# Attention masks added by TensorE, K's norm folded into the exponential's scale, and input tiles held behind K's weights

### What is the reference?

```python
h = rmsnorm(x, g_mix)
z = h @ w_in                       # retention q/k/v/gate, 3 attention groups' q/k/v, 2 gates
ret_branch = (silu(rg) * rmsnorm(retention_chunkwise(rq, rk, rv))) @ w_ret_out
aq = rmsnorm(aq, q_gain)           # per head, 128 values; the same for ak
aq, ak = rotate(aq), rotate(ak)    # rotary, halves of 64
for window, dilation in ((128, 1), (512, 4), (2048, 16)):
    s = q @ k.T * 128 ** -0.5      # own block of 128 keys and the one before
    s = where(0 <= dist <= 128, s, -inf)
    o, lse = softmax(s) @ v, logsumexp(s)
att_branch = merge(os, lses) @ w_att_out
x = x + (gate_r * ret_branch + gate_a * att_branch) @ w_o
x = x + square(relu(rmsnorm(x) @ w_up)) @ w_down
x = x + sigmoid(rmsnorm(x) @ w_pg) * (p @ w_pp)
```

### What does the change do?

Three parts. (1) SyncE waits for K's weight before it issues the load of tile 2 of x, and later weight loads are issued one tile later. (2) In the group with dilation 16, K isn't scaled by its norm: GpSimd's sum goes straight to `qkf` in bf16, and the norm (with 128 ** -0.5 in it) is the per-partition scale of the exponential, which is therefore done in eight pieces of 128 columns rather than two of 512. (3) In the group with dilation 1 the mask is added to the scores in PSUM, by a matmul of the identity with a tile of 0 and -1e30 ahead of the scores; the multiplications by the mask are gone, and `U` and what follows are planned 1.1 us earlier. Beside that the first retention product `rz` goes ahead of the first gate product.

```diff
@@ -161,11 +161,15 @@
                         ev += self.item(n, e)
                         n += 1
                         s = e + LAG + 1.6
-                        ev += [(s, "S", q), (s + 0.5, "ex", q), (s + 1.8, "mk", q), (s + 4.5, "U", q), (s + 5.1, "ut", q)]
+                        ev += [(s, "S", q), (s + 0.5, "ex", q), (s + (4.5 if g else 3.4), "U", q), (s + (5.1 if g else 4.0), "ut", q)]
+                        if g:
+                            ev += [(s + 1.8, "mk", q)]
+                        if q == 2 * NT - 3:
+                            ev += [(s + 3.0, "am", 0)]
                         if g == 1:
                             ev += [(s - 5.0, "ut_in", q)]
                         if g == 0:
-                            ev += [(s - (14.0 if j == 0 else 7.5), "mg_in", j), (s + 5.6, "ob", j), (s + 9.5, "ob_tr", j), (s + 9.9, "ob_cp", j)]
+                            ev += [(s - (14.0 if j == 0 else 7.5), "mg_in", j), (s + 4.5, "ob", j), (s + 8.4, "ob_tr", j), (s + 8.8, "ob_cp", j)]
                         q += 1
                         at += STEP_OWN
                     else:
@@ -239,11 +243,13 @@
     done = {}
     for c in range(32):
+        if c == 0:
+            add("rz", 0, 1.8)
         if not (c % 8 == 1):
-            ev.append((at + (7.7 if c == 0 else 1.8), "sg", c))
+            ev.append((at + (5.9 if c == 0 else 1.8), "sg", c))
             add("gz", c, 3.6)
         if c == 0:
-            add("rz", 0, 4.4)
+            at += 2.6
         elif c % 8 == 0:
             add("rz", c, 1.8)
         if c % 8 == 0:
...
@@ -683,6 +694,20 @@
 def by_act(n):
     return ATT.is_k(n) and ATT.steps[ATT.item_step[n]]["g"] == 0
+KS = (2,)
+def raw_k(n):
+    return ATT.is_k(n) and ATT.steps[ATT.item_step[n]]["g"] in KS
+def scaled(n):
+    return len([m for m in range(n + 1) if not raw_k(m)])
 def mask_of(k, q):
@@ -873,7 +898,10 @@
                 pe.wait_ge(k.r_sil, 2 * NT)
             head_proj(k.pz[2], st, k.wV).then_inc(k.b_v, 1)
         if what == "tr":
-            pe.wait_ge(k.b_sc, i + 1)
+            if raw_k(i):
+                pe.wait_ge(k.b_add, i + 1)
+            else:
+                pe.wait_ge(k.b_sc, scaled(i))
             pe.wait_ge(*pt_copied(k, PT_BEFORE[(what, i)]))
             transposes(k.pt[:], k.qkf[i % 4][:], 4).then_inc(k.b_tr, 1)
         if what == "S":
@@ -884,21 +912,31 @@
             for pr in range(2):
                 if i >= 1:
                     pe.wait_ge(k.b_E, 2 * (i - 1) + pr + 1)
+                added = i >= 2 * NT
+                if added:
+                    if i == 2 * NT:
+                        pe.wait_ge(k.c_am, 2)
+                    am = k.am[:, 256:512] if i == 2 * NT else k.am[:, 0:256]
+                    pe.matmul(k.ps[pr][:], k.ident[:], am.unsqueeze(1).to_broadcast([128, 2, 256]), start=True, stop=False)
                 for hh in range(2):
                     h = 2 * pr + hh
                     for kk in range(2):
                         c0 = (hh * 2 + kk) * 128
                         ins = pe.matmul(k.ps[pr][:, c0:c0 + 128], k.kst[(m - 1 + kk) % KR][:, h * 128:(h + 1) * 128],
-                                        k.qT[i % 3][:, h * 128:(h + 1) * 128], start=True, stop=True)
+                                        k.qT[i % 3][:, h * 128:(h + 1) * 128], start=not added, stop=not added or c0 == 384)
                 ins.then_inc(k.b_S, 1)
         if what == "U":
             m = step_of(i)
             pe.wait_ge(k.b_vc, m + 1)
             if i == 0:
-                pe.wait_ge(k.c_memset, 3)
+                pe.wait_ge(k.c_memset, 4)
                 pe.wait_ge(k.r_rb, 4 * NT)
             for pr in range(2):
-                pe.wait_ge((k.b_P0, k.b_P1)[pr], i + 1)
+                if i < 2 * NT:
+                    pe.wait_ge((k.b_P0, k.b_P1)[pr], i + 1)
+                else:
+                    pe.wait_ge(k.b_E, 2 * i + pr + 1)
                 if i >= 1:
                     pe.wait_ge(k.b_ut, 2 * (i - 1) + pr + 1)
                 for hh in range(2):
@@ -1147,12 +1185,17 @@
             ins.then_inc(k.b_sq, 1)
         if what == "ln":
             act.wait_ge(k.b_sq, i + 1)
-            act.activation(out=k.ln4[i % 3][:], in_=k.ss4[i % 3][:], func=AF.Ln, bias=k.epsc[:, 0:1],
-                           scale=1.0 / 128).then_inc(k.b_ln, 1)
+            is_k, m = raw_k(i), ATT.item_step[i]
+            act.activation(out=k.ln4[i % 3][:], in_=k.ss4[i % 3][:], func=AF.Ln, bias=(k.epsk if is_k else k.epsc)[:, 0:1],
+                           scale=1.0 if is_k else 1.0 / 128).then_inc(k.b_ln, 1)
             act.wait_ge(k.b_ln, i + 1)
-            if i >= 3:
-                act.wait_ge(k.b_sc, i - 2)
-            act.activation(out=k.rs4[i % 3][:], in_=k.ln4[i % 3][:], func=AF.Exp, scale=-0.5).then_inc(k.b_rs, 1)
+            if not is_k and i >= 3:
+                prev = [n for n in range(i - 3, -1, -3) if not raw_k(n)]
+                if prev:
+                    act.wait_ge(k.b_sc, scaled(prev[0]))
+            act.activation(out=(k.rsK[m % KR] if is_k else k.rs4[i % 3])[:], in_=k.ln4[i % 3][:], func=AF.Exp,
+                           scale=-0.5).then_inc(k.b_rs, 1)
         if what == "cp" and by_act(i):
             m = ATT.item_step[i]
             act.wait_ge(k.b_tr, i + 1)
@@ -1175,8 +1218,19 @@
                 act.wait_ge(k.b_S, 2 * i + pr + 1)
                 if i >= 3:
                     act.wait_ge(k.b_U, 2 * (i - 3) + pr + 1)
-                act.activation(out=k.E[i % 3][:, pr * 512:(pr + 1) * 512], in_=k.ps[pr][:], func=AF.Exp,
-                               scale=ATT_SCALE).then_inc(k.b_E, 1)
+                m = step_of(i)
+                if not raw_k(ATT.steps[m]["nk"]):
+                    act.activation(out=k.E[i % 3][:, pr * 512:(pr + 1) * 512], in_=k.ps[pr][:], func=AF.Exp,
+                                   scale=ATT_SCALE).then_inc(k.b_E, 1)
+                    continue
+                if pr == 0:
+                    act.wait_ge(k.b_rs, ATT.steps[m]["nk"] + 1)
+                for hh in range(2):
+                    for kk in range(2):
+                        h, c0 = 2 * pr + hh, (hh * 2 + kk) * 128
+                        ins = act.activation(out=k.E[i % 3][:, pr * 512 + c0:pr * 512 + c0 + 128], in_=k.ps[pr][:, c0:c0 + 128],
+                                             func=AF.Exp, scale=k.rsK[(m - 1 + kk) % KR][:, h:h + 1])
+                ins.then_inc(k.b_E, 1)
         if what == "sg":
             if i == 0:
                 act.wait_ge(k.c_bg, 16)
@@ -1336,8 +1390,8 @@
                     dve.wait_ge(k.b_S, 2 * (q - 3) + 2)
                 dst = k.qT[q % 3]
             dve.tensor_copy(out=dst[:], in_=k.pt[:, 0:512]).then_inc(k.b_cp, 1)
-        if what == "sc":
-            if i == 0:
+        if what == "sc" and not raw_k(i):
+            if scaled(i) == 1:
                 dve.wait_ge(k.r_trqk, NT)
                 dve.wait_ge(k.r_kv, 2 * (NT - 1))
             dve.wait_ge(k.b_add, i + 1)
...
@@ -1501,15 +1556,15 @@
         if what == "kf":
             if T == 0:
                 pool.wait_ge(k.c_rt, 16)
-            if T == 4:
+            if T == 5:
                 load(k.Wv0[:], colw(k.w_in, 1024, 512), k.w_rv[0])
-            if T == 7:
+            if T == 8:
                 load(k.Wv1[:], colw(k.w_in, 1536, 512), k.w_rv[1])
-            if T == 2:
+            if T == 3:
                 load(k.Wq[:], colw(k.w_in, 0, 512), k.w_rq)
-            if T == 10:
+            if T == 11:
                 load(k.Wg0[:], colw(k.w_in, 2048, 512), k.w_rg[0])
-            if T == 13:
+            if T == 14:
                 load(k.Wg1[:], colw(k.w_in, 2560, 512), k.w_rg[1])
                 load(k.msk[:], k.mask01[:, :], k.c_pool)
                 load(k.mskf[:], k.maskf[:, :], k.c_pool)
@@ -1592,7 +1647,17 @@
             pool.tensor_tensor(out=k.cg[i % 4][:], in0=k.tab[m % 3][:], in1=gs[:, g * 256:(g + 1) * 256], op=ALU.mult).then_inc(k.b_cg, 1)
         if what == "add":
             pool.wait_ge(k.b_ab, i + 1)
-            pool.tensor_tensor(out=k.tA[i % 3][:], in0=k.tA[i % 3][:], in1=k.tB[i % 3][:], op=ALU.add).then_inc(k.b_add, 1)
+            if raw_k(i):
+                if i >= 4:
+                    pool.wait_ge(k.b_tr, i - 3)
+                if i == 0:
+                    pool.wait_ge(k.r_trqk, NT)
+                    pool.wait_ge(k.r_kv, 2 * (NT - 1))
+                out = k.qkf[i % 4]
+            else:
+                out = k.tA[i % 3]
+            pool.tensor_tensor(out=out[:], in0=k.tA[i % 3][:], in1=k.tB[i % 3][:], op=ALU.add).then_inc(k.b_add, 1)
         if what == "mk":
             pool.wait_ge(k.b_E, 2 * i + 1)
             e = hv(k.E[i % 3][:, 0:512], 2, 256)
@@ -1603,6 +1668,12 @@
             load(k.wK[2][:], colw(k.w_in, 4608, 512), k.w_k[0])
             load(k.wQ[2][:], colw(k.w_in, 3072, 512), k.w_q[0])
             load(k.wV[2][:], colw(k.w_in, 6144, 512), k.w_v[0])
+        if what == "am":
```

(16 more changed lines are left out.)

### What did one profiled run look like?

One profiled execution on the slowest core, in us unless ns is written; L12 is line 12 of the kernel. 1 busy time (PEld: TensorE's weight loads), 2 busy tenths in 40 slices (PEclk: granted clock), 3 DMA queues, 4 the chain that ended last, 5 costly groups with the idle time before them and its releaser, 6 DMA issues.

```text
span 1619.8 us, 29044 instructions; the slowest of 8 cores (1610.3 to 1619.8 us)
## 1 busy us (share of the span) xinstructions
PE 1486.3 (92%) x8416; PEld 766.6 (47%) x8416; DVE 763.9 (47%) x1252; ACT 660.3 (41%) x2064; POOL 805.3 (50%) x814
## 2 busy tenths in 40 slices
PE   3989999979999899988789999999999999999997
PEld 1445555546665455544334444444444444444443
DVE  2635666557777677888632322330320411403553
ACT  3835555545555566666522222243013022032222
POOL 3736666657677677877622112136126044064443
PEclk9999999989999999999999999999999999999999
DMA  6970111491111723546682102078330333001221
GB/s 161 227 171 24 37 51 49 63 146 45 49 47 44 145 81 98 119 97 129 109 140 79 46 7 66 26 117 131 52 53 1 52 52 50 3 14 24 74 68 72
DMA packets 94056, 122.28 MB, mean 75 GB/s; under 512 B 14032, under 2 KB 73296, under 8 KB 93904
## 3 DMA queue, kind: packets, MB, share of 16 engines
q0 software_dynamic: 45808, 48.93, 20.8%
q1 hardware_dynamic: 48096, 71.50, 14.4%
HBM read 150.19 MB, written 19.14 MB: 105 GB/s over the span
## 4 chain that ended last, share of the span: by engine, by line
PE 77%; DMA 6%; DVE 6%; issue 5%; ACT 3%; POOL 2%; DVEq 0%; SPq 0%; ACTq 0%; POOLq 0%
PE pz L701 45%; PE ps L701 21%; PE pt L706 4%; DMA sb_wb<-w_in 3%; DMA sb_rtb<-rtabs 2%; PE po L701 2%; DVE sb_tB L1321 1%; DVE sb_qkf L1347 1%; PE ps L891 1%; ACT sb_tB L1145 1%; ACT sb_E L1178 1%; PE po L908 1%; DVE sb_mg L1375 0%; DMA scr_att<-sb_ut 0%; ACT sb_kst L1160 0%
## 5 line engine op out<-in xcount | busy, mean ns | idle before, releaser
L701 PE MATMUL pz<-sb_wb,sb_hT_own 128*128 128x512 bf16 x1664 | 394.0, 381 | 0.1
L1494 POOL TENSOR_TENSOR sb_aT<-sb_rl 128x512 bf16<-128x512 f32 x128 | 133.8, 1048 | 244.0 <-ACT sb_rl L1059 243.9
L701 PEld LDWEIGHTS pz<-sb_wb,sb_hT_own 128*128 128x128 bf16 x1664 | 176.9, 113 | 138.7 <-issue 4.8
L1595 POOL TENSOR_TENSOR sb_tA<-sb_tA,sb_tB 128x512 f32<-128x512 f32 x117 | 175.8, 1502 | 124.1 <-DVE sb_tB L1321 112.5
L701 PE MATMUL ps<-sb_wdn,sb_aT 128*128 128x512 bf16 x1024 | 223.9, 379 | 0.0
L701 PE MATMUL pz<-sb_actT,sb_wu 128*128 128x512 bf16 x1024 | 222.0, 379 | 0.0
L1059 ACT ACTIVATE sb_rl<-pz 128x512 f32<-128x512 f32 x128 | 76.4, 597 | 308.5 <-PE pz L701 303.1
L1416 DVE TENSOR_TENSOR sb_x_t<-ps,sb_x_t 128x512 f32<-128x512 f32 x64 | 44.1, 691 | 274.5 <-PE ps L701 274.1
L701 PEld LDWEIGHTS pz<-sb_actT,sb_wu 128*128 128x128 bf16 x1024 | 100.1, 98 | 120.1
L701 PEld LDWEIGHTS ps<-sb_wdn,sb_aT 128*128 128x128 bf16 x1024 | 99.6, 98 | 117.5
L701 PE MATMUL pz<-sb_wb,sb_hT_pre 128*128 128x512 bf16 x464 | 115.0, 393 | 33.7 <-DMA sb_wb<-w_in 20.9
(11 more groups left out here) (200 smaller groups left out, 2305.8 us busy)
## 6 DMA issues: line engine op xcount, KB each, us to landing
sb_wb<-w_in POOLq DMA_DIRECT2D x15, 1024.0 KB, 22.4
sb_tab<-atabs SPq DMA_DIRECT2D x69, 128.0 KB, 2.6
scr_att<-sb_ut SPq DMA_DIRECT2D x32, 264.0 KB, 2.1
sb_xt<-x_pre SPq DMA_DIRECT2D x16, 512.0 KB, 11.4
sb_xt<-x_own SPq DMA_DIRECT2D x16, 512.0 KB, 4.3
sb_wu<-w_up POOLq DMA_DIRECT2D x8, 1024.0 KB, 13.7
sb_wdn<-w_down POOLq DMA_DIRECT2D x8, 1024.0 KB, 19.0
y<-sb_ot SPq DMA_DIRECT2D x16, 512.0 KB, 2.6
```

The lines of the kernel that those rows point to most:

```text
L701: ins = pe.matmul(out, l, r, start=(i == 0), stop=(i == n - 1))
L1494: pool.tensor_tensor(out=k.aT[:, j, tg * 512:(tg + 1) * 512], in0=k.rl1[u % 2][:], in1=k.rl1[u % 2][:], op=ALU.mult).then_inc(k.e_aT, 1)
L1595: pool.tensor_tensor(out=k.tA[i % 3][:], in0=k.tA[i % 3][:], in1=k.tB[i % 3][:], op=ALU.add).then_inc(k.b_add, 1)
```

### How long did it take before?

| | before |
|---|---|
| time, median of 3 runs | 1620.28 us (1620.21 to 1621.04) |
| the profiled execution | 1620.9 us, span of its slowest core 1619.8 us |
| TensorE busy (PE) | 1486.3 us, 92% |
| VectorE busy (DVE) | 763.9 us, 47% |
| ScalarE busy (ACT) | 660.3 us, 41% |
| GpSimd busy (POOL) | 805.3 us, 50% |
| chain that ended last: PE | 77% |
| 260 to 480 us: PE, DVE, ACT busy | 199.21, 145.90, 122.85 us of 220 |
| 650 to 740 us: PE, DVE, ACT, POOL busy | 78.08, 75.42, 60.62, 68.71 us of 90 |
| 740 to 830 us: PE busy | 68.20 us of 90 |

### Faster or slower?

Change in run time: -1.5%.

| | before | after |
|---|---|---|
| time, median | 1620.57 us (1620.21 to 1621.04, 4 runs) | 1597.05 us (4 runs: 1595.40, 1596.83, 1597.26 and 1754.04) |
| ratio to before | | 0.9851, 95% interval 0.9832 to 0.9871 |
| span of the slowest core, which is core 0 in both profiles | 1619.8 us | 1595.8 us |
| PE, DVE, ACT, POOL busy | 1486.3, 763.9, 660.3, 805.3 us | 1492.0, 708.6, 675.3, 773.7 us |

A forecast was written before the change was run, and what follows sets the result against it. TensorE was taken to bound the kernel where the change acts, busy about nine tenths of the attention stages. 1620.3 - 3 - 9 + 0 - 1.5 = 1606.8, so 1607 us, range 1596 to 1618 us.

The forecast's parts named there:

- Start, forecast -3 us: Kernel start: K's first weight lands 5 us earlier, rotary tables behind the held tiles give part back; -3 us.
- Dilation 16, forecast -9 us: First attention group: 32 K items lose a VectorE scaling; 9 of 16.0 us of TensorE's transposes' waits count as gained.
- TensorE's transposes waited 16.0 us for just that tile: First attention group: TensorE's transposes waited 16.0 us, 16 times, for the tile that K's VectorE scaling writes.
- The price on ScalarE: First attention group: eight exponentials of 128 columns replace two of 512 in each of 16 query tiles, +1.05 us.
- Dilation 1, forecast 0: Last attention group: 32 mask matmuls add 7 us on TensorE, shorter waits for ScalarE's and qT copies give 7 back; 0.
- Lighter queues shorten them: Last group: waits of 13.1 us for ScalarE's copy and 10.6 us for VectorE's qT copy shrink; -7 us counted.
- The turn, forecast -1.5 us: Turn into the gates: last U about 1 us earlier, retention product fills the wait for gate weights; -1.5 us.
- The way to slower: Attention: ScalarE's chains +17 us, exposed mask matmuls +7, only 16 us of waits back: 1628 us; slower by over 0.2%: 0.08.

### Why was the prediction right in direction and little more than half in size?

The kernel went from 1620.6 to 1597.05 us; 1607 us was forecast as the likeliest, with 1596 to 1618 us as range. The direction and the range held, but the change brought 23.5 us where 13.5 had been summed up, and the sum's parts lay in the wrong places.

**The main cause.** 15 of the 24.0 us between the two profiled executions fell between the start of dilation 1 and the third gate product: the group went from 134.3 to 126.6 us, the turn into the gates from 37.4 to 30.2. In the group it is masks and order together, and neither alone. With the masks alone added by TensorE the group took 136.9 us, with the earlier planned times alone 137.2 to 138.0, with both, in the whole change, 126.5; the other parts leave it alone (134.2 to 134.6 us with K's norm, the retention product's place or the held tiles as the only change). Over group and turn, taken as one stretch on the median core, the masks alone cost 2.1 us (171.8 to 173.9), the planned times alone gave 1.5 (to 170.3), the retention product put first gave 3.9 (to 167.9): 3.3 us in sum. The whole change gave 15.4 (to 156.4). K's norm, the other part of the change, left group and turn without a gain when it was made alone (172.7 us for the two). The order before had `ob`'s transposes directly behind K's on one PSUM bank (11.7 us of waits for ScalarE's copy) and the copy of qT behind a late `U` in VectorE's list (8.5 us, of which 5.5 stayed when only the masks were gone). Moving `U` and `ob_tr` forward removes the first, but with the masks in place `U` then waits 12.4 us for GpSimd; only without them is the exponential ready in time. With the masks on TensorE and `ob_tr` early but `U` late the group took 132.1 us, so of the 10.4 us between masks alone and the full change `ob_tr`'s place gives 4.8 and `U`'s 5.6.

**Start, forecast -3 us.** The step was that K's weight lands 5 us earlier and the rotary tables give part back. The weight landed 8.3 us earlier on core 0 (15.01 us instead of 23.29), the first rotation started 4.5 us earlier, and the first attention item 1.5 us earlier. What took it back were a table that lands 6.41 us after its issue behind the held tiles, and the clock: after that idle time two K products took 3.57 and 3.34 us instead of 1.89, at a granted clock of 0.74 in the stretch. (The very first K product is slow in both kernels, 3.43 and 3.57 us.) Other cores kept 2 to 11 us, one lost 0.4. In the three kernels with held tiles the last core reached the first attention item at 324.9 to 325.0 us, in the five without at 326.2 to 328.4: 2.5 us between the means. With only the tiles held there is one execution, 1619.87 us beside 1623.38 to 1625.25. So the term was right in cause and size; the clock was not in it, and TensorE wasn't wholly idle for 26 us, as it ran transposes for 1.01 us at 10.87 us.

**Dilation 16, forecast -9 us.** The step that failed is "TensorE's transposes waited 16.0 us for just that tile", read as K's. The tile has the same name for K and Q, and the transposes that waited 0.91 us in each residue were followed by the copy into `qT`: they were Q's. In the changed kernel the line runs 15 times in the group, for Q alone, and TensorE still waits 12.7 us for it, against 14.4 over the same items before. The group itself gained 3.0 us on core 0, and VectorE was busy 133.0 us in it before and 100.5 after, so 32.6 us of relief bought 3. With K's norm as the only change the kernel took 0.25% less (ratio 0.9975, 0.9966 to 0.9984), about 4 us, and the two groups up to dilation 1 together took 6.0 us less on the median core, 314.4 to 308.4. What came on top doesn't lie inside dilation 4, whose items 56 to 84 took 103.5 us in both kernels, but mostly at the edge between the groups: items 47 to 50 took 11.3 us instead of 12.8, as the first Q's transposes waited 0.9 us instead of 2.3. That core 0 gained 8.9 us over the two groups in the whole change, just what had been forecast for the first, is luck: 2.5 of them are one wait for `qT` in dilation 4 of the kernel before, which lasts 0.9 us at most on the other cores. The price on ScalarE was right: eight exponentials took 2.18 us for a tile instead of 1.09, 1.09 more where 1.05 had been estimated, and no wait of TensorE ends on them in that group. ScalarE's timelines of one tile, after and then before:

```profile
434.69 2.18 ACT L1231 ACTIVATE sb_E<-ps,sb_rsK 128x128 bf16<-128x128 f32 x8
```

```profile
437.68 1.09 ACT L1178 ACTIVATE sb_E<-ps 128x512 bf16<-128x512 f32 x2
```

A single one of 128 columns has a median of 388 ns in the trace, and neighbours overlap: each begins 249 or 250 ns after the one before. The Trainium skill, "ScalarE: Activation LUTs", section "What ACT_TABLE_LOAD costs", gives 186 ns + 0.833 ns per column, 93 ns more for a per-partition operand, and about 93 ns of overlap between neighbours; an estimate from that page is 386 ns for one, and 2.44 us for eight in a row. The trace agrees for one; for the row it has 2.18 us, so the overlap here is larger, 139 ns, and the measurement decides.

**Dilation 1, forecast 0.** The 32 matmuls were priced rightly: 708.18 to 708.39 us is 0.21 us for one, 7 us in all, and they do stand behind qT. The term that was mis-sized is what the waits give back: 7 us were counted, and 21.4 us of waits fell to 7.3, that is 14, which less the 7 us of matmuls is about what the group gained. "Lighter queues shorten them" was also the wrong reason. With the masks alone the queues were just as light and the waits fell only by 3.4 us; the earlier places in the lists did the rest.

**The turn, forecast -1.5 us.** It gave 7.2 us. Only the earlier last `U` and the filled wait were seen, and too small. The filled wait was taken for one for the gate weights; in the trace TensorE waits there 3.2 us for VectorE's rotation of the last item. It had a second price that the forecast left out: the 12 matmuls behind it took 4.30 us at a granted clock of 0.66, and 2.75 us once the idle time was gone. With the retention product first as the only change the turn fell from 37.5 to 33.6 us on the median core and the kernel by 0.25% (ratio 0.9975, 0.9964 to 0.9985). With the earlier planned times as the only change the turn fell to 32.9 us, and in the whole change to 29.9.

**The way to slower.** It had ScalarE's extra 1.05 us in every chain from scores to `U`. That chain didn't bound the group: the waits that end last there are for Q's scaling, and the group got shorter. The other half, mask matmuls that stay exposed, is what the masks alone showed in part: the last group grew by 2.6 us of the 7.

### What carries over to other kernels?

A wait for a tile that two kinds of item share has to be split by item before it is counted as gain: look at one cycle of the timeline and see whose work stands behind it. Where each engine runs a fixed list, ask of a cheaper step which list entries may now move forward, since the gain can lie in the move: here either half of the pair alone made the group longer, and both made it 7.7 us shorter. And price an idle gap of TensorE with the matmuls that follow it, not only with its own length.

### What did the runs show of the hardware?

A VectorE multiplication with two inputs in SBUF, started while GpSimd is in an instruction, takes longer by nearly what GpSimd's instruction has left; one that started first isn't slowed, and GpSimd takes longer instead. Mask multiplications of 128x512 in bf16 took VectorE a median of 1030 ns in the kernel before and 448 ns in the changed one, in the tiles that use `mskf` (21 of them before, one in dilation 1; 20 after); in the tile looked at, GpSimd's addition ran from 438.32 to 439.59 us over VectorE's mask at 438.87, while after the change GpSimd's own mask ended at 437.13 and VectorE's started at 436.97. The `ob` product took 1.24 us beside a GpSimd multiplication (714.23 us, after) and 0.69 us while GpSimd was idle (727.34 us, before). The lines of the masks, before and after:

```profile
L1352 DVE TENSOR_TENSOR sb_E<-sb_E,sb_mskf x21: 426/1030/1092, 357.9 to 679.6; 128x512 bf16<-128x512 bf16 x21
```

```profile
L1406 DVE TENSOR_TENSOR sb_E<-sb_E,sb_mskf x20: 426/448/1083, 357.3 to 637.9; 128x512 bf16<-128x512 bf16 x20
```

Who comes first decides, as the two timelines of the kernel before show. The first scaling began 0.23 us ahead of GpSimd's addition and took 0.68 us, and the addition took 1.58; the second began while GpSimd had 0.58 us left and took 1.13.

```profile
721.10 0.68 DVE L1347 TENSOR_TENSOR sb_qkf<-sb_tA,sb_rs 128x512 bf16<-128x512 f32 x1
...
724.31 1.13 DVE L1347 TENSOR_TENSOR sb_qkf<-sb_tA,sb_rs 128x512 bf16<-128x512 f32 x1
```

```profile
721.33 1.58 POOL L1595 TENSOR_TENSOR sb_tA<-sb_tA,sb_tB 128x512 f32<-128x512 f32 x1 [2.23 <-DVE sb_tB L1321]
...
724.16 0.73 POOL L1592 TENSOR_TENSOR sb_cg<-sb_tab,sb_kgs 128x256 f32<-128x256 f32 x1
```

Over the eight cores of that trace, 712 of these scalings began while GpSimd was idle and had a median of 0.68 us, though GpSimd started an instruction before the end of 671 of them; the 224 others had a median of 1.00 us. GpSimd's addition of the rotated halves took 1.27 us where no scaling, mask or `ob` product was at work on VectorE as it began, and 1.58 us in the 626 cases where one had 0.35 to 0.5 us left (medians; times on GpSimd are rough).

The Trainium skill, "GPSIMD Engine Reference", in its table of properties (section "Specifications"), says that GpSimd's SBUF interfaces are shared with VectorE, with contention when a VectorE instruction has two SBUF inputs. By that statement, the trace agrees: these multiplications have two. So a split of one job between the two engines, as the masks were, bought less than its halves suggest.
